# Combining stage: sums in PSUM on TensorE for every second tile, roots two tiles ahead, six tiles in flight

**Profile.** How to read it: one execution, slowest core, us unless ns; L and a number is a source line. 1 busy time by engine, 2 the same in 40 slices (tenths; PEclk the granted TensorE clock), 3 DMA queues, 4 the chain that set the end, 5 groups by cost and what they waited for, 6 DMA issues and landing times. The chain is left out here.

```text
span 2752.8 us, 43279 instructions
## 1 busy us (share of the span) xinstructions
PE 2386.6 (87%) x13174; PEld 2000.1 (73%) x13175; DVE 1749.7 (64%) x2931; ACT 1062.4 (39%) x1801; POOL 1268.9 (46%) x1785
## 2 busy tenths in 40 slices
PE   6669899999999999999969981899999999999700
PEld 3458788888888888888748871688888888888600
DVE  1556767777667777667657775644486655665367
ACT  3333333333333333333211110744486655664222
POOL 1465663445444444444335551533375553454176
PEclk9889999999999999999989985899999999999855
DMA  9634536343344343443544431966698886888485
GB/s 353 215 120 138 191 118 232 145 148 128 109 171 148 145 148 122 168 153 144 201 160 153 152 130 44 376 242 232 233 387 328 335 310 253 291 322 312 170 296 202
DMA packets 250817, 566.01 MB, mean 206 GB/s; under 512 B 54956, under 2 KB 105396, under 8 KB 241332
## 3 DMA queue, kind: packets, MB, share of 16 engines
q1 hardware_dynamic: 226212, 479.95, 48.0%
q0 software_dynamic: 11808, 43.00, 4.6%
q10 hardware_dynamic: 12656, 41.33, 3.7%
HBM read 446.32 MB, written 117.88 MB: 205 GB/s over the span
## 5 line engine op out<-in xcount | busy, mean ns | idle before, releaser
L1254 PE MATMUL handed_pa<-handed_hm,handed_w_hi 128*128 128x512 f32 x2016 | 699.3, 416 | 8.5 <-ACT delta_conv_in L892 7.8
L2110 POOL TENSOR_TENSOR expert_down_lo<-expert_raw,expert_down_hi 128x1024 fp32r<-128x1024 f32 x128 | 330.8, 2617 | 201.8 <-ACT expert_down_hi L2146 201.8
L1254 PE MATMUL handed_pa<-handed_hm,handed_w_lo 128*128 128x512 f32 x1008 | 417.0, 414 | 0.0
L1254 PEld LDWEIGHTS handed_pa<-handed_hm,handed_w_hi 128*128 128x128 f32 x2016 | 361.1, 192 | 56.1 <-ACT delta_conv_in L892 8.9
L2203 DVE TENSOR_TENSOR expert_up_lo<-expert_raw,expert_up_hi 128x1024 fp32r<-128x1024 f32 x256 | 323.5, 1333 | 14.1 <-ACT expert_up_hi L2146 13.2
L2146 ACT CAST expert_up_hi<-expert_raw 128x1024 fp32r<-128x1024 f32 x256 | 246.8, 1062 | 52.9 <-DMA expert_raw<-in_w_up 52.9
L1012 DVE SCALAR_TENSOR_TENSOR delta_conv_acc<-delta_conv_in,handed_conv_all,delta_conv_acc 128x512 f32<-128x512 f32 x288 | 216.5, 752 | 20.0 <-ACT delta_conv_acc L896 19.8
L1254 PEld LDWEIGHTS handed_pa<-handed_hm,handed_w_lo 128*128 128x128 f32 x1008 | 191.7, 190 | 28.6
L769 POOL TENSOR_SCALAR delta_base_t<-delta_base_l 32x256 f32<-32x256 f32 x32 | 20.3, 635 | 361.6 <-DMA delta_base_l<-low_rows 361.6
L1282 PE MATMUL delta_b<-delta_inv,delta_lower 128*128 128x128 f32 x768 | 124.4, 286 | 50.1 <-ACT delta_k_end L932 48.1
L2298 PE MATMUL expert_p_gate<-expert_up_hi,expert_x_hi 128*128 128x512 f32 x384 | 155.1, 404 | 12.7 <-DVE expert_x_lo L2209 10.1
(11 more groups left out here) (343 smaller groups left out, 5518.2 us busy)
## 6 DMA issues: line engine op xcount, KB each, us to landing
expert_raw<-in_w_gate SPq DMA_DIRECT2D x128, 512.0 KB, 6.8
expert_raw<-in_w_up SPq DMA_DIRECT2D x128, 512.0 KB, 8.3
expert_raw<-in_w_down SPq DMA_DIRECT2D x64, 1024.0 KB, 9.0
handed_w_hi<-w_split SPq DMA_DIRECT2D x24, 2048.0 KB, 8.2
handed_w_lo<-w_split SPq DMA_DIRECT2D x24, 2048.0 KB, 13.3
y_rows<-expert_y_out ACTq DMA_DIRECT2D x50, 512.0 KB, 6.6
handed_w_raw<-in_w_in SPq DMA_DIRECT2D x128, 128.0 KB, 2.6
w_split<-handed_w_hi SPq DMA_DIRECT2D x8, 2048.0 KB, 6.9
```

What stands on the lines that cost most here:

```text
L1254: last = nc.tensor.matmul(bank_of(c, i)[:], w[i % 2][:, k, c, :], hm[:, (i // KT) % 2, (0, 1, 0)[part], k, :], start=(n == 0), stop=(n == ...
L2110: nc.gpsimd.tensor_tensor(lo, raw[i][:, j, :], hi.bitcast(F32), ALU.subtract).then_inc(lo_made[i], 1)
```

**Starting point.**

| What | Value |
|---|---|
| Median of three runs | 2759.9 us (2758.72 to 2764.15) |
| The profiled execution's own time | 2754.5 us |
| Its span | 2752.8 us |
| Busy share of the span: TensorE, VectorE, ScalarE, GpSimd | 87%, 64%, 39%, 46% |
| TensorE's last matmul before the combining stage starts at | 2601.0 us |
| First instruction of the combining stage | 2611.1 us |
| First gather issued by GpSimd | 2619.6 us |
| First use of gathered rows (ScalarE) | 2625.0 us |
| Last instruction on GpSimd ends | 2749.1 us |

**Computes.**

```python
def expert_dispatch(xf, expert_idx, gate, w_gate, w_up, w_down):
    ...
    yb = lax.map(ffn, (xb, blk_e)).reshape(rows, D)
    contrib = yb[dest] * gate.reshape(-1)[order][:, None].astype(yb.dtype)
    return jnp.zeros((N, D), yb.dtype).at[tok].add(contrib)

def layer_norm(x, g, b):
    xf = x.astype(jnp.float32)
    mu = jnp.mean(xf, -1, keepdims=True)
    xc = xf - mu
    var = jnp.mean(xc * xc, -1, keepdims=True)
    return (xc * lax.rsqrt(var + LN_EPS) * g + b).astype(x.dtype)

def reference(...):
    ...
        y = hier_moe(hf, moe_w_grp[i], ...)
        x = layer_norm(alpha * x + (1.0 + gt2) * y, ln2_g[i], ln2_b[i])
    return x
```

**Modification.** Only `combine_phase` changes. Even tiles: ScalarE makes two diagonal matrices that hold the gates, and TensorE adds the residual (through the identity) and the two gathered tiles (through the diagonals) in PSUM, from where VectorE takes the statistics and ScalarE normalises; VectorE adds the row `b` itself. Odd tiles are summed as before, and GpSimd adds the row `b`. The statistics and the root run two tiles ahead of the multiplication instead of one. Six tiles of input are in flight, and there are three output buffers. The gathers read their indices in place, without copies, and GpSimd waits for the rows `g` and `b` only at its first bias row. SyncE's queue now stores the outputs, ScalarE's no longer does, and the loops are unrolled. In the diff the lines taken out are left out, except one; they stand in the listing above.

```diff
             down(last - 1, lambda w, k, n: w[:, FT + k, n * QW:(n + 1) * QW])
-DEEP = 4
+DEEP = 6
+OUTS = 3
 def combine_phase(nc, y_rows, choice_row, choice_gate, x_scaled, ln2_g, ln2_b, out):
...
     with ExitStack() as ctx:
         sb, ps, sem = allocators(nc, ctx, "combine")
...
+        many = lambda name, shape, n, dt=F32: [sb(f"{name}{i}", shape, dt) for i in range(n)]
         rows = sb("rows6", [P, NA], I32)
         gates = sb("gates6", [P, NA])
         g_row = sb("g_row6", [P, D])
         b_row = sb("b_row6", [P, D])
         half_neg = sb("half_neg6", [P, 1])
         eps = sb("eps6", [P, 1])
...
+        ident = sb("ident6", [P, P])
+        y = [many(f"y6_{c}", [P, D], DEEP) for c in range(2)]
+        xt = many("xt6", [P, D], DEEP)
+        diag = many("diag6", [P, 2, P], 2)
+        res = many("res6", [P, D], 2)
         stats = sb("stats6", [P, 2, 6])
...
+        mean_var = many("mean_var6", [P, 2], 2)
+        rstd = many("rstd6", [P, 1], 2)
+        shift = many("shift6", [P, 1], 2)
         shift_m = sb("shift_m6", [P, 1])
...
+        o = many("o6", [P, D], OUTS)
+        acc = [ps(f"acc6_{i}", [P, 2, QW]) for i in range(2)]
+        consts, ident_made, rows_loaded, vec_loaded = (sem(n) for n in "consts6 ident_made6 rows_loaded6 vec_loaded6".split())
         y_gathered = [[sem(f"y_gathered{c}_{i}") for i in range(DEEP)] for c in range(2)]
         x_loaded = [sem(f"x_loaded6_{i}") for i in range(DEEP)]
...
+        out_stored = [sem(f"out_stored6_{i}") for i in range(OUTS)]
+        (diag_made, summed_pe, first_scaled, second_added, x_added, stat_done, aggr_done, var_eps, rstd_done,
+         mean_scaled, shift_done, normed, g_done, b_done_dve, b_done_pool) = (sem(n) for n in (
+            "diag_made6 summed_pe6 first_scaled6 second_added6 x_added6 stat_done6 aggr_done6 var_eps6 rstd_done6 "
+            "mean_scaled6 shift_done6 normed6 g_done6 b_done_dve6 b_done_pool6").split())
+        x_v, out_v = (a.rearrange("(t p) d -> t p d", p=P) for a in (x_scaled, out))
+        gate = lambda t, c: gates[:, c * NT + t:c * NT + t + 1]
         block = ctx.enter_context(nc.Block())
...
+        def on_pe(t):
+            return t % 2 == 0
+        def nth(t):
+            return t // 2 + 1
+        def arrived(t):
+            return 16 * (t // DEEP + 1)
+        def summed(t):
+            return acc[t // 2 % 2][:].rearrange("p b n -> p (b n)") if on_pe(t) else res[t // 2 % 2][:]
         @block.sync
         def _(sp):
...
             sp.dma_start(rows[:], choice_row).then_inc(rows_loaded, 16)
             sp.dma_start(gates[:], choice_gate).then_inc(rows_loaded, 16)
+            def load_x(t):
+                if t >= DEEP:
+                    sp.wait_ge(summed_pe if on_pe(t - DEEP) else x_added, nth(t - DEEP))
+                sp.dma_start(xt[t % DEEP][:], x_v[t]).then_inc(x_loaded[t % DEEP], 16)
+            def store(t):
+                sp.wait_ge(b_done_dve if on_pe(t) else b_done_pool, nth(t))
+                sp.dma_start(out_v[t], o[t % OUTS][:]).then_inc(out_stored[t % OUTS], 16)
+            load_x(0)
+            load_x(1)
             sp.dma_start(g_row[:], ln2_g.to_broadcast([P, D])).then_inc(vec_loaded, 16)
             sp.dma_start(b_row[:], ln2_b.to_broadcast([P, D])).then_inc(vec_loaded, 16)
...
+            for t in range(2, DEEP):
+                load_x(t)
+            for t in range(NT):
+                if t + DEEP < NT:
+                    load_x(t + DEEP)
+                store(t)
+            for i in range(OUTS):
+                sp.wait_ge(out_stored[i], 16 * ((NT - 1 - i) // OUTS + 1))
         @block.gpsimd
         def _(pool):
             nc.gpsimd.memset(half_neg[:], -0.5).then_inc(consts, 1)
             nc.gpsimd.memset(eps[:], 1e-5).then_inc(consts, 1)
...
+            nc.gpsimd.memset(ident[:], 0.0).then_inc(consts, 1)
+            pool.wait_ge(consts, 3)
+            nc.gpsimd.affine_select(out=ident[:], in_=ident[:], compare_op=ALU.not_equal, fill=1.0, base=0,
+                                    pattern=[[-1, P]], channel_multiplier=1).then_inc(ident_made, 1)
             pool.wait_ge(rows_loaded, 32)
...
+            def gather(t):
+                if t >= DEEP:
+                    pool.wait_ge(summed_pe if on_pe(t - DEEP) else second_added, nth(t - DEEP))
                 for c in range(2):
...
+                    nc.gpsimd.indirect_dma_start(y[c][t % DEEP][:], None, y_rows,
+                                                 bass.IndirectOffsetOnAxis(ap=rows[:, c * NT + t:c * NT + t + 1].bitcast(U32), axis=0)
+                                                 ).then_inc(y_gathered[c][t % DEEP], 16)
+            def inverse_std(t):
+                pool.wait_ge(aggr_done, t + 1)
+                if t >= 2:
+                    pool.wait_ge(normed, t - 1)
+                nc.gpsimd.tensor_tensor(rstd[t % 2][:], mean_var[t % 2][:, 1:2], eps[:], ALU.add).then_inc(var_eps, 1)
+                pool.wait_ge(var_eps, t + 1)
+                nc.gpsimd.tensor_tensor(rstd[t % 2][:], rstd[t % 2][:], half_neg[:], ALU.pow).then_inc(rstd_done, 1)
+            def add_row(t):
+                pool.wait_ge(vec_loaded, 32)
+                pool.wait_ge(g_done, t + 1)
+                nc.gpsimd.tensor_tensor(o[t % OUTS][:], o[t % OUTS][:], b_row[:], ALU.add).then_inc(b_done_pool, 1)
+            for t in range(DEEP):
+                gather(t)
+            inverse_std(0)
+            inverse_std(1)
+            for t in range(NT):
+                if t + 2 < NT:
+                    inverse_std(t + 2)
+                if t + DEEP < NT:
+                    gather(t + DEEP)
+                if not on_pe(t):
+                    add_row(t)
         @block.scalar
         def _(act):
             act.wait_ge(rows_loaded, 32)
...
+            act.wait_ge(ident_made, 1)
+            def weigh(t):
+                if on_pe(t):
+                    if t >= 4:
+                        act.wait_ge(summed_pe, nth(t - 4))
+                    for c in range(2):
+                        last = nc.scalar.activation(diag[t // 2 % 2][:, c, :], ident[:], ACT.Copy, scale=gate(t, c))
+                    last.then_inc(diag_made, 1)
+                else:
+                    act.wait_ge(y_gathered[0][t % DEEP], arrived(t))
+                    nc.scalar.activation(y[0][t % DEEP][:], y[0][t % DEEP][:], ACT.Copy, scale=gate(t, 0)).then_inc(first_scaled, 1)
+            def normalise(t):
+                act.wait_ge(shift_done, t + 1)
+                if t >= OUTS:
+                    act.wait_ge(out_stored[t % OUTS], 16 * (t // OUTS))
+                nc.scalar.activation(o[t % OUTS][:], summed(t), ACT.Identity, bias=shift[t % 2][:], scale=rstd[t % 2][:]).then_inc(normed, 1)
+            weigh(0)
+            weigh(2)
+            weigh(1)
+            normalise(0)
+            for t in range(1, NT):
+                if t + 3 < NT and on_pe(t + 3):
+                    weigh(t + 3)
+                if t + 1 < NT and not on_pe(t + 1):
+                    weigh(t + 1)
+                normalise(t)
         @block.vector
         def _(dve):
+            dve.wait_ge(rows_loaded, 32)
+            def statistics(t):
+                if on_pe(t):
+                    dve.wait_ge(summed_pe, nth(t))
+                else:
+                    dve.wait_ge(first_scaled, nth(t))
+                    dve.wait_ge(y_gathered[1][t % DEEP], arrived(t))
+                    if t >= 4:
+                        dve.wait_ge(normed, t - 3)
+                    nc.vector.scalar_tensor_tensor(summed(t), y[1][t % DEEP][:], gate(t, 1), y[0][t % DEEP][:], ALU.mult, ALU.add).then_inc(second_added, 1)
+                    dve.wait_ge(x_loaded[t % DEEP], arrived(t))
+                    dve.wait_ge(second_added, nth(t))
+                    nc.vector.tensor_tensor(summed(t), summed(t), xt[t % DEEP][:], ALU.add).then_inc(x_added, 1)
+                    dve.wait_ge(x_added, nth(t))
+                if t >= 1:
+                    dve.wait_ge(aggr_done, t)
+                for h in range(2):
+                    nc.vector.bn_stats(stats[:, h, :], summed(t)[:, h * QW:(h + 1) * QW]).then_inc(stat_done, 1)
+                dve.wait_ge(stat_done, 2 * t + 2)
+                if t >= 2:
+                    dve.wait_ge(shift_done, t - 1)
+                nc.vector.bn_aggr(mean_var[t % 2][:], stats[:]).then_inc(aggr_done, 1)
+            def shifted(t):
+                dve.wait_ge(rstd_done, t + 1)
+                if t >= 1:
+                    dve.wait_ge(shift_done, t)
+                nc.vector.tensor_scalar(shift_m[:], mean_var[t % 2][:, 0:1], rstd[t % 2][:], None, ALU.mult).then_inc(mean_scaled, 1)
+                dve.wait_ge(mean_scaled, t + 1)
+                if t >= 2:
+                    dve.wait_ge(normed, t - 1)
+                nc.vector.tensor_scalar(shift[t % 2][:], shift_m[:], -1.0, None, ALU.mult).then_inc(shift_done, 1)
+            def scale_rows(t):
+                dve.wait_ge(normed, t + 1)
```

(93 more changed lines are left out.)

**After the run.** The kernel now needs 0.53% less time.

The changed kernel takes 2744.65 us, the median of five runs (2742.71 to 2748.96), against 2759.9 us. The ratio is 0.9947, with a 95% interval of 0.9937 to 0.9958: about 15 us faster. The prediction said 2745 us.

A forecast was written before the change was run, and what follows sets the result against it. The prediction took the last stage's loop between VectorE and GpSimd as the bound. About 10 us from seven pairs, 4 us at the start and 1 to 2 us from copies and register work gave 2759.9 - 15 = 2745 us, range 2735 to 2753.

The forecast's parts named there:

- the stage is a loop between VectorE and GpSimd: Last stage: VectorE, 5.4 us busy of 7.09 us a tile, waits otherwise for the reciprocal root in GpSimd's queue.
- two tiles take 9.5 us of VectorE's own work and 2 us for a collision with GpSimd's bias row: Last stage, two tiles: VectorE's work falls from 10.8 to 9.5 us; its addition beside GpSimd's bias row adds 2 us.
- small gaps add 1.2 us: Last stage: small gaps of 1.2 us bring two tiles to about 12.7 us, against 14.2 before.
- seven pairs gain 1.5 us each: Last stage: each of seven pairs of tiles gets 1.5 us shorter, about 10 us together.
- the start gains 4 us: Start of the last stage: GpSimd skips a 7.2 us wait but issues twelve gathers before its first root; 4 us credited.
- 1 to 2 us more come from the index copies: Last stage: index copies and register work go, which saves 1 to 2 us more.
- TensorE's six matmuls take about 6 us for two tiles: Last stage: six f32 matmuls of 512 columns at half clock take about 6 us for two tiles, hidden.
- the prediction's strongest rival: Last stage: TensorE's sums take 10 us, unhidden, 16 us for two tiles, 2772 us; slower by over 0.2% had chance 0.05.
- the DMA engines come close to their bound: Last stage: DMA busy share rises from 0.84 to 0.94 at 6.35 us a tile; six tiles in flight cover it.

**Why the prediction was right in its time, and where its sum was off.**

The main cause of the measured gain is that TensorE sums every second tile, which takes two passes off VectorE: with those sums put back on VectorE, and the rest as changed, the kernel took 2757.7 us (a ratio to before of 0.9982 against 0.9947, with intervals that lie apart), and the last stage 137.4 us instead of 127.3. That is 10.1 of the 14.4 us by which the stage became shorter (141.7 us before). The other 4.3 us came with the rest of the change together: it gained 4.4 us up to tile 3 and 2.1 us in the last four tiles, lost 0.5 us in the steady part between them and 1.7 us at the end. The prediction said 2745 us, and the kernel takes 2744.65 us; but the terms of the sum were off in both directions, and that they met is partly luck.

- That the stage is a loop between VectorE and GpSimd: right. Before the change VectorE waited 1.34 us a tile for a root from GpSimd, after it 0.73 us; in two tiles of the steady part it is now busy 11.6 of 13.3 us. Giving VectorE four more passes in eight tiles, taken from GpSimd, made the stage faster and not slower, so what the two engines do to each other is part of the bound. All of the change but TensorE's sums takes two tiles from 10.8 us busy and 3.4 idle to 12.7 busy and 1.6 idle; the sums on TensorE then bring the busy time down to 11.6.
- That two tiles take 9.5 us of VectorE's own work and 2 us for a collision with GpSimd's bias row: right. GpSimd's bias row of the odd tile meets VectorE's of the even one, which then takes 3.25 us and not 1.22; 11.6 us busy were measured for 11.5 forecast. With all bias rows on VectorE the kernel took 2740.0 us, 12.0 us for two tiles. No run leaves all bias rows on GpSimd beside TensorE's sums, so whether half of them is better than that stays open.
- That small gaps add 1.2 us, which makes 12.7 us for two tiles: this term was too small. VectorE was idle 1.7 us and two tiles took 13.3 us. Nearly all of it, 1.46 us, is two waits for a root. A root two tiles ahead runs beside VectorE's row `g` and its bias row, and these hold up its two small operations on GpSimd: they take 0.99 and 0.69 us on average where they took 0.19 and 0.57. Such a rise was not in the sum. With roots one tile ahead nothing of VectorE's ran beside them, and the wait was 0.95 us: running two ahead hides 0.2 us of it.
- That seven pairs gain 1.5 us each, about 10 us: near in its total (3.5 + 7.1 us were measured), wrong in its make-up. In the steady part a pair gained 0.9 us, four pairs 3.5 us. The last four tiles gained 7.1 us. Of these, 3.4 us are a loss of the kernel before, which the sum didn't have: tiles 14 and 15 took 9.0 and 8.6 us there instead of 7.1, because GpSimd's bias row fell on VectorE's addition of the residual once no gathers stood ahead of it. TensorE's sums and the roots two ahead both have a share in these four tiles: they took 31.8 us before, 24.7 us after, 29.7 us with the sums back on VectorE and 27.4 us with the roots one tile ahead.
- That the start gains 4 us from the wait of 7.2 us for the rows `g` and `b`, and that 1 to 2 us more come from the index copies: the stretch up to tile 3 gained 5.5 us, but mostly not for these reasons. The statistics of tile 1 were done only 1.8 us sooner (25.2 us after the start of the stage instead of 27.0). With that wait alone taken out of the kernel before, the stage became 1.6 us shorter: the gathers left 4 us sooner and the rows landed 1.5 us sooner, since the DMA engines were already busy 0.97 to 1.00 of that time. No separate gain of the copies can be seen. The other 3.7 us lie between tile 1 and tile 3, where the statistics now run ahead of the multiplications: with roots one tile ahead this stretch took 13.7 us, as before the change (13.9), and not 10.1.
- The end was not in the sum: from the last statistics to the end are now 14.0 us instead of 12.3, since the row `g` of tile 13 and VectorE's row `b` of tile 14 now stand behind the last statistics. With roots one tile ahead it took 11.3 us.
- That TensorE's six matmuls take about 6 us for two tiles even at half clock, and are hidden: hidden they are, but the price was wrong. It was taken from a row of transposes through the identity, some 0.12 us apart for 128 columns at full clock, or 0.5 us for 512; a plain float32 matmul of 512 columns cost 0.85 us at full clock and 1.7 us at half. So the six of an even tile would be 10 us at half clock, just what the prediction's strongest rival had asked for (sums too slow to be hidden, 2772 us). They took 7.3 us because the granted clock rose from 0.50 to 0.78 on the average once TensorE had work. The rival's time still did not come: in the steady part VectorE waited for roots alone, and never for TensorE's sums. The Trainium skill, FP8 and Floating Point Precision, TensorE Precision Notes, gives a true FP32 matmul four passes through the array; an estimate from it, 4 times 512 columns at 2.4 GHz, is 0.85 us. The trace agrees, with 0.85 us from start to start.
- That the DMA engines come close to their bound but six tiles in flight cover it: the conclusion held, the reason did not. The DMA engines reached a busy share of 0.93 and 341 GB/s in the steady part where all bias rows had moved to VectorE, against 0.87 and 303 GB/s in the changed kernel. Six tiles are needed for another reason: with four in flight the kernel took 2769.4 us, 17.0 us for two tiles, because GpSimd issues the gathers of tile t+4 behind the root of tile t+2, and 12.5 us pass from the issue to the end of TensorE's sum. With roots one tile ahead and four in flight it took 2747.7 us, 13.7 us for two tiles. The deeper buffers are the price of the roots two ahead; with roots one ahead they gave nothing (2747.1 us with six in flight, 2747.7 with four).
- How much the roots two ahead bring by themselves is small and not settled. Put back to one ahead, the stage took 132.2 us with six tiles in flight and 130.3 us with four, instead of 127.3, but the medians, 2747.1 and 2747.7 us, don't separate these kernels from the changed one. The parts are not independent: this difference and that of TensorE's sums add up to more than the whole gain.

**What to carry to other kernels.**

Before giving GpSimd a pass over whole tiles to relieve VectorE, look at what VectorE does beside it: an addition of VectorE with two inputs in SBUF went from 1.2 to 3.2 us beside GpSimd's bias row, and VectorE did eight more passes in less time once GpSimd had none. Count buffers from the place in the queue where a load is issued to its use: a queue that runs one step further ahead in its other work needs more buffers for the loads that stand behind that work. And when work leaves a bounding engine, ask what moves up and what it will now meet: of 2.5 us taken off VectorE in two tiles, 1.0 us came out.

**What the runs showed of the hardware.**

VectorE and GpSimd hold each other up at either size of operation: GpSimd's addition on 128x1 elements took 0.19 us alone and 1.05 us when VectorE's 1.17 us addition had begun 0.17 us ahead of it. Statistics on VectorE, with one input, took 1.29 us for two beside GpSimd's bias row and away from it. VectorE's SCALAR_TENSOR_TENSOR, with two inputs, kept its 1.28 us when it came first, and GpSimd's pass beside it grew from 2.34 to 3.32 us. TensorE's granted clock was 0.50 in the whole stage before, where the engine idled, and 0.78 on average in the steady part after, where single stretches show 0.50 and 1.00: it went up and down between the levels of 1.2 and 2.4 GHz. A plain float32 matmul of 512 columns cost 0.85 us at the upper level and 1.7 us at the lower. The 16 DMA engines were busy 0.99 to 1.00 of the time at 367 to 401 GB/s in the first 8 us of gathers and loads, and in that stretch a gather issued 4 us sooner brought its rows 1.5 us sooner.
